# Working each feed-forward's inner width in four groups in place of two

## The chip, the cores and the metric

One core of one Trainium2 chip runs the whole kernel in one launch. The metric is the device time of one execution in microseconds (us), the median of several. In the text PE is TensorE, PEld its weight load, DVE VectorE, ACT ScalarE, POOL GpSimd, and SP the engine that only issues transfers.

## The reference

Two layers act on 512 latent tokens and 256 context tokens, width 1024. Each layer is a half-step feed-forward, a token mixer and a second half-step feed-forward, each behind a modulated norm. The context drops out after the last mixer.

```
def swiglu(y, w_in, w_out):
    a, gt = jnp.split(y @ w_in, 2, axis=-1)          # inner width 2816 = 22 chunks of 128
    return (jax.nn.silu(a) * gt) @ w_out

xl = xl + 0.5 * ml[2] * swiglu(modulate_in(xl, g[0], ml[0], ml[1]), f_in[0], f_out[0])
...                                                  # mixer: pool, conv, differential and neighbourhood attention
xl = xl + 0.5 * ml[8] * swiglu(modulate_in(xl, g[2], ml[6], ml[7]), f_in[1], f_out[1])
# modulate_in(x, g, shift, scale) = rmsnorm(x, g) * (1 + scale) + shift
# all ml, mc = silu(c) @ w_mod + b_mod : 9 x 1024 columns for each layer
```

## The kernel before

Everything is feature-major: 128 features in the partitions, 768 tokens (512 in the last feed-forward) along the free axis. A matrix product is done as three fp32r products: high part of the weight by high part of the data, low by high, high by low. The program is a list of phases (`plan_phases`). A feed-forward is `up`, `down`, `up`, `down`: an `up` phase makes one group of 11 inner chunks (`FG`), one pair of units for each chunk (slot 0 the SiLU half, slot 1 the other half, 8 k-chunks each), and stores them in `h_hi` and `h_lo`; the `down` phase behind it multiplies that group by its rows of the output weight, 8 units of 11 k-chunks in 4 pairs, and adds each to `x`. All engines walk the same list, each in its own program order, tied together by semaphores.

For each unit SP fetches the weight into `raw[s]` (L411), ACT rounds it to `w_hi[s]` (`split_hi`, L638), DVE subtracts to get `w_lo[s]` (`split_lo`, L946), PE multiplies (L1426). There are two slots s; the split for a pair is done behind the unit of the pair before it. At the end of an `up` pair DVE multiplies the halves (L1052), ACT rounds to `h_hi` (L707), DVE makes `h_lo` (L1056). At the end of a `down` unit DVE adds the scaled product to `x` (L1086); in the feed-forward's last `down` ACT also squares (L644) and DVE sums the squares (L988).

Into these pairs the modulation product for later is spread, one block of 256 columns for one pair (`plan_mod_blocks`): POOL fetches `mod_raw` (L472), DVE multiplies and accumulates it (`mod_block`, 16 instructions, L962 and L964) at the start of its pair, POOL rounds the sum to `mod_hi` (L480) and `mod_lo` (L482), and PE adds it up over partitions at the end of the pair (`mod_reduce`, L1434), waiting for `mod_lo`:

```
pe.wait_ge(sems["mod_parts"], b - (MOD_FIRST - 1))
```

Then DVE stores it (`mod_finish`, L972 to L978). The pair's own DVE work stands behind `mod_block` in program order.

The last pair of a feed-forward (`run_last`, `down_last`) is worked in two passes: first 512 tokens of both units, then the other 256. Between them, at a third of the way through the second pass's first unit, PE reduces the squares (`norm_reduce`, L1443), so that root, reciprocal (L993) and the next phase's normalised `y` can start for the first 512 tokens while the second pass runs:

```
if s == 0 and k == p.kc // 3:
    norm_reduce(p.tokens, 0)
```

Of the kernel before, what the change touches and what calls it, by code (L numbers as in the profile page):

```python
# [37 lines left out]
DC = D // P  # L38
F = 2816
FC = F // P  # L40
FG = FC // 2
N_MOD = 9
GRID_W = 64
GRID_H = LAT // GRID_W
# [49 lines left out]
def plan_phases():  # L94
    out, unit = [], 0

    def add(name, layer, half, group, pairs, kc, tokens):
        nonlocal unit
        p = Phase(name, layer, half, group, pairs, kc, tokens, unit)
        if out:  # L100
            out[-1].next_kc = kc
        out.append(p)
        unit += 2 * pairs

    for layer in range(LAYERS):
        last = layer == LAYERS - 1
        for half in range(2):
            tokens = LAT if last and half == 1 else TOK
            for group in range(2):
                add("up", layer, half, group, FG, DC, tokens)  # L110
                add("down", layer, half, group, DC // 2, FG, tokens)
            if half == 0:
                add("mix_in", layer, half, 0, Z_UNITS // 2, DC, TOK)
                add("mix_out", layer, half, 0, DC // 2, DC, LAT if last else TOK)
    return out
# [5 lines left out]
def plan_mod_blocks():  # L121


    out, block = [], MOD_FIRST
    for p in PHASES:
        n = min(p.pairs - p.after_norm, MOD_ALL - block) if p.name in ("up", "down") else 0
        out.append((block, n))
        block += n
    return out
# [84 lines left out]
def trunk(nc, xT, cond, w_mod, b_mod, gains, g_final, w_up, w_down, w_in, w_out, pool_w, conv_pw,  # L214
# [12 lines left out]
        return nc.alloc_sbuf_tensor_at(name, shape, dtype, offset=at)  # L227

    x = place("x", [P, DC, TOK])
    raw = [place(f"w_raw{s}", [P, FG, P]) for s in range(2)]  # L230
    w_hi = [place(f"w_hi{s}", [P, FG, P], F32R) for s in range(2)]
    w_lo = [place(f"w_lo{s}", [P, FG, P], F32R) for s in range(2)]
    at_mod = cursor[0]
    mod_raw = place("mod_raw", [P, DC, MOD_COLS])
    rope_t = place("rope_t", [P, 4, LAT], at=at_mod)
# [142 lines left out]
    with nc.Block() as block:  # L378


        @block.sync
        def _(sp):
            def load(dst, src, name="inputs"):
                sp.dma_start(dst, src).then_inc(sems[name], 16)

            load(cvec[:, :, :], cond, "cond")
            load(mod_bias[:, :, :], b_mod)
            load(x[:, :, :], xT, "x_in")
            load(gain[:, :, :], gains)
            load(gain_f[:, :], g_final)  # L390
            load(ident[:, :], consts[0])
            load(pairsum[:, :], consts[1])
            load(backward[:, :], consts[2])
            load(mask[:, :, :], masks)
            load(cvecs[:, :, :, :], conv_vec)
            load(ctaps[:, :, :, :], conv_taps)
            load(sub_g[:, :], subln)
            load(lam_rows[:, :, :, :], lam_in.partition_broadcast(P))

            def source(p, i, s):  # L400
                if p.name == "up":
                    return w_up[p.layer, p.half, p.group * FG + i, s]
                if p.name == "down":
                    return w_down[p.layer, p.half, p.group, 2 * i + s]
                return (w_in if p.name == "mix_in" else w_out)[p.layer, 2 * i + s]

            def fetch(p, i, s, wait=True):

                if wait:
                    sp.wait_ge(sems["split_lo"], 2 * i + (p.first + s - 1))  # L410
                sp.dma_start(raw[s][:, 0:p.kc, :], source(p, i, s)).then_inc(sems[raw_loaded[s]], 16)  # L411

            def stack_heads(layer):

                scored = scores_before(layer)
                per_head = diff_scores(layer) // HEADS
                for h in range(HEADS):
                    if h % 2 == 0:

                        sp.wait_ge(sems["qk_hi"], 4 * layer + h + 2)  # L420
                        sp.wait_ge(sems["qk_lo"], 4 * layer + h + 2)
                    if h == 1:

                        sp.wait_ge(sems["conv_pw"], WC * (layer + 1))
                    if h >= 2:

                        sp.wait_ge(sems["scores"], scored + (h - 1) * per_head)
                    if h == 2:

                        sp.wait_ge(sems["stacked1"], 16 * 12 * (2 * layer + 1))  # L430
                    for s in range(2):
                        c = h // 2
                        rows = slice(DIFF_DH * ((2 * h + s) % 4), DIFF_DH * ((2 * h + s) % 4) + DIFF_DH)
                        nq = TOK if layer < LAYERS - 1 else LAT
                        parts = {"q_hi": qk_hi[c][rows, 0:nq], "q_lo": qk_lo[rows, c, 0:nq],
                                 "k_hi": qk_hi[WC + c][rows, :], "k_lo": qk_lo[rows, WC + c, :]}
                        for tile, names in ((stacks[h][s], ("q_hi", "q_hi", "q_lo")), (stacks[h][2 + s], ("k_hi", "k_lo", "k_hi"))):
                            for r, name in enumerate(names):
                                src = parts[name]
                                n = nq if name[0] == "q" else TOK  # L440
                                sp.dma_start(tile[DIFF_DH * r:DIFF_DH * r + DIFF_DH, 0:n].bitcast(F32), src.bitcast(F32)).then_inc(sems[f"stacked{h % 2}"], 16)

            for p in PHASES:
                if p is PHASES[0]:
                    for s in range(2):
                        fetch(p, 0, s, wait=False)
                if p.name == "mix_out":
                    for s in range(2):
                        fetch(p, 0, s)
                    stack_heads(p.layer)  # L450
                start = 1 if p is PHASES[0] or p.name == "mix_out" else 0
                with loop(sp, start, p.pairs) as i:
                    for s in range(2):
                        fetch(p, i, s)
            for half, (a, b, _) in enumerate(halves(LAT)):
                sp.wait_ge(sems["final"], DC * (half + 1))
                sp.dma_start(out[:, :, a:b], o_final[:, :, a:b]).then_inc(sems["out_stored"], 16)
            sp.wait_ge(sems["out_stored"], 32)
# [3 lines left out]
        def _(pool):  # L462
# [143 lines left out]
            for n_phase, (p, (b0, n)) in enumerate(zip(PHASES, MOD_PLAN)):  # L606
                if p.name == "mix_in":
                    mixer(p.layer, b0)

                    pool.wait_ge(sems["rope_done"], p.layer + 1)  # L610
                if n and b0 < fetched:
                    round_mod(b0)
                    b0, n = b0 + 1, n - 1
                if n:
                    with loop(pool, b0, b0 + n) as b:
                        fetch_mod(b)
                        round_mod(b)
                if p.name == "mix_out" or p.name == "down" and p.group == 1:
                    if n_phase + 1 < len(PHASES) and MOD_PLAN[n_phase + 1][1]:

                        fetch_mod(MOD_PLAN[n_phase + 1][0])
                        fetched = MOD_PLAN[n_phase + 1][0] + 1
                    if n_phase + 1 < len(PHASES):
                        normalize(p.tokens)
# [3 lines left out]
        def _(act):  # L628
# [291 lines left out]
            for p, (b0, mods) in zip(PHASES, MOD_PLAN):  # L920
                if p.name == "up":
                    up(p, mods)
                elif p.name == "down":
                    down(p, mods, squares=p.group == 1)
                    if p.group == 1:
                        down_last(p, next_norm(p))
                elif p.name == "mix_in":
                    mix_in(p)
                    mixer(p.layer)
                else:  # L930
                    down(p, 0, squares=True)
                    down_last(p, next_norm(p))
# [3 lines left out]
        def _(dve):  # L936
# [456 lines left out]
            for p, (b0, mods) in zip(PHASES, MOD_PLAN):  # L1393
# [1 line left out]

                    up(p, b0 - p.after_norm, mods)
                elif p.name == "down":
                    down(p, b0, mods, squares=p.group == 1, gate=2 if p.half == 0 else 8)
                    if p.group == 1:
                        down_last(p, b0, mods, next_norm(p))  # L1400
                elif p.name == "mix_in":
                    mix_in(p)
# [14 lines left out]
        def _(pe):  # L1417
# [52 lines left out]
            def run(p, b0, mods, rhs_hi, rhs_lo, ready, made):  # L1470
# [42 lines left out]
                else:  # L1513
                    parts = [(a, b, with_mod, p.tokens) for a, b, with_mod in segments(p, mods)]
                for a, b, with_mod, tokens in parts:
                    if b == p.pairs and (p.name == "mix_out" or p.name == "down" and p.group == 1):
                        run_last(p, b0, with_mod, rhs_hi, rhs_lo)
                    elif b - a == 1:
                        body(a, a == 0, with_mod, tokens)
# [187 lines left out]
            for p, (b0, mods) in zip(PHASES, MOD_PLAN):  # L1707
# [9 lines left out]
                    if p.name == "up":  # L1717
                        hidden[0] += p.pairs
                else:
                    run(p, b0, mods, h_hi, h_lo, "hidden_lo", hidden[0] - FG)  # L1720
                    if p.group == 1:
                        y_made[0] += 2 * DC

            norm_reduce(LAT, 1)
# [93 lines left out]
```

## Time and profile before

| | |
|---|---|
| median of 3 runs | 3075.28 us (3058.76 to 3076.28) |
| span of the profiled execution | 3070.1 us |
| PE busy | 2898.3 us, 94% of the span |
| DVE busy | 1706.6 us, 56% |
| ACT busy | 856.2 us, 28% |
| POOL busy | 481.9 us, 16% |
| mean granted TensorE clock | 0.959 |

The span runs from the first to the last instruction of the one profiled execution. That execution's own time as the runs are timed is not recorded; the median of the runs is 5.2 us above the span. Matmul ends are modelled, so a busy PE is not proof of a PE at its peak; the starts of successive matmuls say more.

### The profile page before, as it was taken

Reading aid. Unit: us, or ns where it says so; the run is one execution under the profiler, and the core shown is the slowest. Engines: PE = TensorE matmul, PEld = TensorE weight load, DVE = VectorE, ACT = ScalarE, POOL = GpSimd, SP = SyncE. Lnnn points to the kernel's source line nnn. Section 1 sums busy time; section 2 is a strip of 40 time slices with the busy share of each in tenths; the row PEclk is TensorE's granted clock in tenths of the full one; section 3 lists DMA queues with packets and bytes.
Section 4 is the critical chain, followed back from the end, with each engine's and each line's share of the span. In section 5 each row is a group of like instructions: output and inputs, shape, how many; then the busy total and the mean of one; then the engine's idle time right before and its main releaser. Section 6 shows DMA issues by size and latency. Waiting matters only on the chain.

```text
span 3070.1 us, 39980 instructions
## 1 busy us (share of the span) xinstructions
PE 2898.3 (94%) x14770; PEld 2347.7 (76%) x14770; DVE 1706.6 (56%) x2709; ACT 856.2 (28%) x1147; POOL 481.9 (16%) x407
## 2 busy tenths in 40 slices
PE   6999999999779999999999899999998879999998
PEld 6888888877644478888888788888876744778887
DVE  7676667669663356666676772222247664533334
ACT  3221122131363332211221422112232264422222
POOL 1111112114322001211211110000004232000000
PEclk8999999999877999999999999999999979999999
DMA  5333233321220012332333232112212220123232
GB/s 199 108 124 121 99 130 115 118 77 55 61 60 7 20 50 96 130 128 92 126 125 119 69 116 70 61 55 68 71 47 90 68 64 7 55 88 102 85 98 80
DMA packets 63375, 264.95 MB, mean 86 GB/s; under 512 B 8880, under 2 KB 11824, under 8 KB 53680
## 3 DMA queue, kind: packets, MB, share of 16 engines
q1 hardware_dynamic: 50608, 180.17, 18.4%
q0 software_dynamic: 11520, 75.11, 7.5%
q10 hardware_dynamic: 1152, 8.39, 0.7%
q8 instruction: 61, 1.00, 0.1%
q14 instruction: 34, 0.28, 0.0%
HBM read 252.89 MB, written 2.10 MB: 83 GB/s over the span
## 4 chain that ended last, share of the span: by engine, by line
PE 83%; DVE 10%; ACT 4%; issue 2%; DMA 1%; POOL 0%; SPq 0%; ACTq 0%; DVEq 0%
PE ps L1426 73%; PE ps L1667 2%; DVE conv_acc L1185 2%; PE ps L1594 2%; PE ps L1622 1%; PE ps L1602 1%; DVE w_lo L946 1%; DVE rstd L993 1%; PE ps L1434 1%; DVE nmax L1290 1%; ACT e_sb L858 1%; DMA x<-in_xT 1%; ACT probs_t L872 1%; DVE mod_start_acc L1367 1%; DVE y_hi L1029 0%
## 5 line engine op out<-in xcount | busy, mean ns | idle before, releaser
L1426 PE MATMUL ps<-y_hi,w_hi 128*128 128x512 f32 (+1 forms) x3184 | 913.0, 350 | 62.2 <-DVE w_lo L946 30.2
L1426 PE MATMUL ps<-y_lo,w_hi 128*128 128x512 f32 (+1 forms) x3184 | 903.0, 347 | 0.0
L1426 PE MATMUL ps<-y_hi,w_lo 128*128 128x512 f32 (+1 forms) x3184 | 902.2, 347 | 0.0
L1426 PEld LDWEIGHTS ps<-y_hi,w_hi 128*128 128x128 f32 x3184 | 520.4, 190 | 162.7 <-issue 36.5
L638 ACT ACTIVATE w_hi<-w_raw 128x1024 fp32r<-128x1024 f32 (+1 forms) x290 | 326.5, 1127 | 1070.9 <-PE ps L1426 1070.9
L1426 PEld LDWEIGHTS ps<-y_lo,w_hi 128*128 128x128 f32 x3184 | 516.7, 190 | 83.1
L1426 PEld LDWEIGHTS ps<-y_hi,w_lo 128*128 128x128 f32 x3184 | 517.5, 190 | 80.6 <-issue 0.2
L946 DVE TENSOR_TENSOR w_lo<-w_raw,w_hi 128x1024 fp32r<-128x1024 f32 (+1 forms) x290 | 392.6, 1354 | 326.2 <-ACT w_hi L638 324.1
L964 DVE SCALAR_TENSOR_TENSOR mod_acc<-mod_raw,cact,mod_acc 128x256 f32<-128x256 f32 x896 | 360.2, 479 | 0.0
L1426 PE MATMUL ps<-h_hi,w_hi 128*128 128x512 f32 (+1 forms) x1254 | 356.3, 343 | 0.0
L1426 PE MATMUL ps<-h_lo,w_hi 128*128 128x512 f32 (+1 forms) x1254 | 354.5, 342 | 0.0
L1426 PE MATMUL ps<-h_hi,w_lo 128*128 128x512 f32 (+1 forms) x1254 | 353.9, 342 | 0.0
L1052 DVE TENSOR_TENSOR hid_buf<-act_buf,ps 128x768 f32<-128x768 f32 (+1 forms) x88 | 78.1, 887 | 380.0 <-PE ps L1426 380.0
L1086 DVE SCALAR_TENSOR_TENSOR x<-ps,gates,x 128x512 f32 (+1 forms) x116 | 69.9, 637 | 343.9 <-PE ps L1426 343.6
L480 POOL TENSOR_TENSOR mod_hi<-mod_acc,ones_r 128x512 fp32r<-128x512 f32 x64 | 106.8, 1669 | 980.8 <-DVE mod_acc L964 980.8
L1426 PEld LDWEIGHTS ps<-h_hi,w_hi 128*128 128x128 f32 x1254 | 204.1, 188 | 31.7 <-issue 0.7
L1426 PEld LDWEIGHTS ps<-h_hi,w_lo 128*128 128x128 f32 x1254 | 203.1, 188 | 31.7 <-issue 0.7
L1426 PEld LDWEIGHTS ps<-h_lo,w_hi 128*128 128x128 f32 x1254 | 203.1, 188 | 31.0
L702 ACT ACTIVATE act_buf<-ps 128x768 f32<-128x768 f32 (+1 forms) x88 | 66.7, 758 | 513.7 <-PE ps L1426 513.6
L1290 DVE TENSOR_REDUCE nmax<-ps 128x1 f32<-128x768 f32 (+1 forms) x120 | 99.7, 846 | 128.2 <-PE ps L1602 99.2
L600 POOL TENSOR_TENSOR sq<-x,rstd 128x256 f32<-128x256 f32 x48 | 44.7, 946 | 744.4 <-DVE rstd L993 707.5
L858 ACT ACTIVATE e_sb<-ps,nmax 128x768 f32<-128x768 f32 (+1 forms) x120 | 97.7, 815 | 146.0 <-DVE nmax L1290 126.1
(161 smaller groups left out, 2241.3 us busy)
## 6 DMA issues: line engine op xcount, KB each, us to landing
w_raw<-in_w_up SPq DMA_DIRECT2D x176, 512.0 KB, 3.5
mod_raw<-in_w_mod POOLq DMA_DIRECT2D x64, 1024.0 KB, 5.2
w_raw<-in_w_down SPq DMA_DIRECT2D x64, 704.0 KB, 4.1
w_raw<-in_w_in SPq DMA_DIRECT2D x36, 512.0 KB, 3.5
mod_start<-in_w_mod ACTq DMA_DIRECT2D x8, 1024.0 KB, 22.1
w_raw<-in_w_out SPq DMA_DIRECT2D x16, 512.0 KB, 3.5
stack<-qk_hi SPq DMA_DIRECT2D x48, 96.0 KB, 2.1
band<-in_rpb POOLq DMA_DIRECT2D x16, 224.0 KB, 6.8
```

The costliest lines, as they stand in the source:

```text
L480: pool.tensor_tensor(mod_hi[:, :, :], mod_acc[:, :, :], ones2, ALU.mult).then_inc(sems["mod_rounded"], 1)
L638: act.activation(w_hi[s][:, 0:kc, :], raw[s][:, 0:kc, :], ACT.Copy).then_inc(sems["split_hi"], 1)
L702: act.activation(act_buf[:, 0:n], slot[0][:, 0:n], ACT.Silu).then_inc(sems["slot_free0"], 1)
L858: act.activation(e_sb[:, e, keys], slot[s][:, keys], ACT.Exp, bias=nmax[:, e:e + 1], accum_out=esum[:, e:e + 1]).then_inc(sems["exp"], 1)
L946: dve.tensor_tensor(w_lo[s][:, 0:kc, :], raw[s][:, 0:kc, :], w_hi[s][:, 0:kc, :].bitcast(F32), ALU.subtract).then_inc(sems["split_lo"], 1)
L964: ins = dve.scalar_tensor_tensor(mod_acc[:, tok, :], mod_raw[:, k, :], c, mod_acc[:, tok, :], ALU.mult, ALU.add)
L1052: dve.tensor_tensor(hid_buf[:, 0:n], act_buf[:, 0:n], slot[1][:, 0:n], ALU.mult).then_inc(sems["slot_free1"], 1)
L1086: ins = dve.scalar_tensor_tensor(x[:, 2 * i + s, lo:hi], slot[s][:, lo:hi], gates[:, k, bass.ds(2 * i + s, 1)], x[:, 2 * i + s, lo:hi], AL ...
L1185: ins = dve.scalar_tensor_tensor(conv_acc[c][:, 0:conv_out], src, w, conv_acc[c][:, 0:conv_out], ALU.mult, ALU.add)
L1290: dve.tensor_reduce(nmax[:, e:e + 1], slot[s][:, keys], AX_X, ALU.max, negate=True).then_inc(sems["neg_max"], 1)
L1426: mm = pe.matmul(slot[s][:, at:at + b - a], w[s][:, k, :], r[:, k, a:b], start=(k == 0 and n == 0), stop=(k == kc - 1 and n == 2))
L1594: mm = pe.matmul(slot[s][:, a:b], z[rows, q, at:at + P], z[rows, key, a:b], start=True, stop=not (band and a == 0))
```

## The change

The 22 inner chunks of each feed-forward are worked in groups of 6, 5, 6 and 5: `up(6) down(6) up(5) down(5) up(6) down(6) up(5) down(5)`. The `up` phases together make the same 22 chunks. Each `down` phase still has 8 units in 4 pairs, now of 6 or 5 k-chunks, and there are four of them for a feed-forward, so `x` is updated four times in place of twice. The weight buffers go from 11 to 8 chunks, `h_hi` and `h_lo` from 11 to 6; the `down` weight is fetched as a slice of its old layout. The plan of modulation blocks gives each `down` phase one block, in its first pair, where before each of its 4 pairs had one; the blocks left over go to later `up` phases. The tests for "last group" follow.

```
-FG = FC // 2
+GROUPS = (6, 5, 6, 5)
+GROUP_AT = (0, 6, 11, 17)
+DOWN_AT = (0, 6, 0, 6)
+FG = max(GROUPS)
...
-            for group in range(2):
-                add("up", layer, half, group, FG, DC, tokens)
-                add("down", layer, half, group, DC // 2, FG, tokens)
+            for group, chunks in enumerate(GROUPS):
+                add("up", layer, half, group, chunks, DC, tokens)
+                add("down", layer, half, group, DC // 2, chunks, tokens)
...
-        n = min(p.pairs - p.after_norm, MOD_ALL - block) if p.name in ("up", "down") else 0
+        n = {"up": p.pairs - p.after_norm, "down": 1}.get(p.name, 0)
+        n = min(n, MOD_ALL - block)
...
-    raw = [place(f"w_raw{s}", [P, FG, P]) for s in range(2)]
-    w_hi = [place(f"w_hi{s}", [P, FG, P], F32R) for s in range(2)]
-    w_lo = [place(f"w_lo{s}", [P, FG, P], F32R) for s in range(2)]
+    raw = [place(f"w_raw{s}", [P, DC, P]) for s in range(2)]
+    w_hi = [place(f"w_hi{s}", [P, DC, P], F32R) for s in range(2)]
+    w_lo = [place(f"w_lo{s}", [P, DC, P], F32R) for s in range(2)]
...
                 if p.name == "down":
-                    return w_down[p.layer, p.half, p.group, 2 * i + s]
+                    at = DOWN_AT[p.group]
+                    return w_down[p.layer, p.half, p.group // 2, 2 * i + s, :, at:at + p.kc]
...
-                    down(p, b0, mods, squares=p.group == 1, gate=2 if p.half == 0 else 8)
-                    if p.group == 1:
+                    down(p, b0, mods, squares=p.group == len(GROUPS) - 1, gate=2 if p.half == 0 else 8)
+                    if p.group == len(GROUPS) - 1:
...
-                    run(p, b0, mods, h_hi, h_lo, "hidden_lo", hidden[0] - FG)
+                    run(p, b0, mods, h_hi, h_lo, "hidden_lo", hidden[0] - p.kc)
```

## Rows read from the trace of the kernel before

**Rows 1.** Page, the chain that ended last, shares of the span.
```profile
PE 83%; DVE 10%; ACT 4%; issue 2%; DMA 1%; POOL 0%; SPq 0%; ACTq 0%; DVEq 0%
```

**Rows 2.** Chain in time (start us, us, what): last `up` pair into `down`.
```profile
239.87 16.80 PE ps L1426 x96
...
257.13 23.10 PE ps L1426 x132
```

**Rows 3.** Timeline of VectorE (start, us) from the end of `up`.
```profile
256.71 0.96 DVE L1052 TENSOR_TENSOR hid_buf<-act_buf,ps 128x768 f32<-128x768 f32 x1 [4.63 <-PE ps L1426]
258.12 1.62 DVE L946 TENSOR_TENSOR w_lo<-w_raw,w_hi 128x1408 fp32r<-128x1408 f32 x1 [0.46 <-ACT w_hi L638]
259.67 0.95 DVE L1056 TENSOR_TENSOR h_lo<-hid_buf,h_hi 128x768 fp32r<-128x768 f32 x1
...
262.79 5.62 DVE L964 SCALAR_TENSOR_TENSOR mod_acc<-mod_raw,cact,mod_acc 128x256 f32<-128x256 f32 x14
268.72 1.14 DVE L1086 SCALAR_TENSOR_TENSOR x<-ps,gates,x 128x512 f32<-128x512 f32 x2 [0.30 <-PE ps L1426]
```

**Rows 4.** Timeline of GpSimd and VectorE behind two modulation blocks.
```profile
268.51 1.03 POOL L480 TENSOR_TENSOR mod_hi<-mod_acc,ones_r 128x512 fp32r<-128x512 f32 x1 [13.63 <-DVE mod_acc L964]
269.62 1.29 POOL L482 TENSOR_TENSOR mod_lo<-mod_acc,mod_hi 128x512 fp32r<-128x512 f32 x1
...
361.66 1.42 DVE L946 TENSOR_TENSOR w_lo<-w_raw,w_hi 128x1024 fp32r<-128x1024 f32 x1 [0.79 <-ACT w_hi L638]
...
362.07 2.16 POOL L482 TENSOR_TENSOR mod_lo<-mod_acc,mod_hi 128x512 fp32r<-128x512 f32 x1
```

**Rows 5.** Groups by line and shape, all executions: mean ns of one split.
```profile
L946 DVE TENSOR_TENSOR w_lo<-w_raw,w_hi 128x1024 fp32r<-128x1024 f32 x226 | 283.1, 1253 | 284.2 <-ACT w_hi L638 283.5
...
L946 DVE TENSOR_TENSOR w_lo<-w_raw,w_hi 128x1408 fp32r<-128x1408 f32 x64 | 109.5, 1711 | 42.0 <-ACT w_hi L638 40.5
```

**Rows 6.** Page, transfers: count, KB each, median us to landing.
```profile
mod_raw<-in_w_mod POOLq DMA_DIRECT2D x64, 1024.0 KB, 5.2
w_raw<-in_w_down SPq DMA_DIRECT2D x64, 704.0 KB, 4.1
```

**Rows 7.** Chain in time: `down` of 11 k-chunks into the next norm.
```profile
1691.26 15.40 PE ps L1426 x66
...
1707.13 1.08 PE ps L1426 x9
1708.21 1.90 PE ps L1443 x4
...
1746.15 17.08 PE ps L1426 x96
```

**Rows 8.** Chain in time: `mix_out`, 8 k-chunks, no modulation, into the next norm.
```profile
1103.90 18.91 PE ps L1426 x92
...
1124.24 2.00 PE ps L1443 x4
...
1162.27 18.41 PE ps L1426 x96
```

**Rows 9.** Timeline of TensorE: two single waits in `mix_in` phases.
```profile
718.13 1.00 PE L1426 MATMUL ps<-y_hi,w_hi 128*128 128x512 f32 x2 [2.44 <-DVE w_lo L946]
...
2347.80 0.51 PE L1426 MATMUL ps<-y_hi,w_hi 128*128 128x512 f32 x1 [2.31 <-DVE w_lo L946]
```

**Rows 10.** Windows behind those waits; PEclk is the column before DMA share.
```profile
719.00:720.00 1.00, 1.00 (x5) 0.81 (x4) 1.00 (x1) 0.00 (x0) 0.92 (x2) 0.50 0.86 172
...
721.00:722.00 1.00, 1.00 (x6) 0.86 (x5) 1.00 (x1) 0.00 (x0) 0.92 (x2) 0.74 0.02 8
...
2347.00:2349.00 2.00, 1.20 (x5) 1.01 (x6) 2.00 (x3) 0.16 (x1) 1.86 (x3) 1.00 0.14 16
```

**Rows 11.** Windows late in the first and in the second mixer's attention.
```profile
940.00:980.00 40.00, 39.21 (x85) 16.20 (x84) 9.93 (x16) 10.42 (x22) 9.79 (x7) 0.66 0.11 12
...
2580.00:2622.00 42.00, 39.35 (x138) 17.69 (x138) 15.87 (x21) 17.46 (x28) 4.40 (x3) 1.00 0.00 1
```

More of the change, by code:

```diff
@@ L401, in source @@
                 if p.name == "up":
-                    return w_up[p.layer, p.half, p.group * FG + i, s]
+                    return w_up[p.layer, p.half, GROUP_AT[p.group] + i, s]
                 if p.name == "down":
-                    return w_down[p.layer, p.half, p.group, 2 * i + s]
+                    at = DOWN_AT[p.group]
+                    return w_down[p.layer, p.half, p.group // 2, 2 * i + s, :, at:at + p.kc]
                 return (w_in if p.name == "mix_in" else w_out)[p.layer, 2 * i + s]
@@ L617, in _ @@
                         round_mod(b)
-                if p.name == "mix_out" or p.name == "down" and p.group == 1:
+                if p.name == "mix_out" or p.name == "down" and p.group == len(GROUPS) - 1:
                     if n_phase + 1 < len(PHASES) and MOD_PLAN[n_phase + 1][1]:
@@ L923, in _ @@
                 elif p.name == "down":
-                    down(p, mods, squares=p.group == 1)
-                    if p.group == 1:
+                    down(p, mods, squares=p.group == len(GROUPS) - 1)
+                    if p.group == len(GROUPS) - 1:
                         down_last(p, next_norm(p))
@@ L1397, in _ @@
                 elif p.name == "down":
-                    down(p, b0, mods, squares=p.group == 1, gate=2 if p.half == 0 else 8)
-                    if p.group == 1:
+                    down(p, b0, mods, squares=p.group == len(GROUPS) - 1, gate=2 if p.half == 0 else 8)
+                    if p.group == len(GROUPS) - 1:
                         down_last(p, b0, mods, next_norm(p))
@@ L1515, in run @@
                 for a, b, with_mod, tokens in parts:
-                    if b == p.pairs and (p.name == "mix_out" or p.name == "down" and p.group == 1):
+                    if b == p.pairs and (p.name == "mix_out" or p.name == "down" and p.group == len(GROUPS) - 1):
                         run_last(p, b0, with_mod, rhs_hi, rhs_lo)
@@ L1719, in _ @@
                 else:
-                    run(p, b0, mods, h_hi, h_lo, "hidden_lo", hidden[0] - FG)
-                    if p.group == 1:
+                    run(p, b0, mods, h_hi, h_lo, "hidden_lo", hidden[0] - p.kc)
+                    if p.group == len(GROUPS) - 1:
                         y_made[0] += 2 * DC
```

## The prediction

> **What bounds the kernel now.** I read the chain that ended last first: PE carries 83% of it [rows 1]. Next comes where in time it sits on PE. Through the feed-forwards the chain is an unbroken row of matmuls: the last `up` pair starts at 239.87, runs 16.80, and `down` starts at 257.13; the 0.46 between them is `mod_reduce`, two matmuls [rows 2]. So a change of phase costs PE nothing today, and no other engine's time counts as long as PE never waits. The number of main matmuls stays the same with the change. There is nothing of PE to win in these phases; the question is only which new waits appear. A k-chunk of one unit is 6 matmuls, 23.10/132 x 6 = 1.05 us [rows 2]; a `down` unit shrinks from 11.55 us to 6.30 (6 chunks) or 5.25 (5 chunks), and with it everything that was hidden behind a unit has half the cover.
>
> **What stays hidden.** Each feed-forward has 16 more `down` units, 64 in all, each with a fetch, two splits and an update of `x`. The elements split stay the same. By the two measured shapes of `split_lo`, 1253 and 1711 ns [rows 5], a line gives 0.95 us for 6 chunks and 0.80 for 5. An update is 1.14 [rows 3]. The next pair's split needs the end of the unit in the same slot, then update and split: 1.14 + 0.95 = 2.1 us, while PE works the other slot for 5.25 us; in the last feed-forward, with 512 tokens, for 15 x 0.233 = 3.5 us (0.233 is 15.40/66, rows of 512 columns [rows 7]). Cost nothing; were that cover gone, it would be up to 2 us for each of 64 units. The fetch gets smaller than the 4.1 us that 704 KB take [rows 6], in a period of two units, 10.5 us. At the turn from `up` to `down`, the last chunk's `h_lo` ends today at 260.62, 3.95 us behind the last matmul [rows 3]; its split shrinks by 0.67 and its wait for ACT's split (0.46) goes too, so 2.9 us. PE needs this chunk after 0.46 + 4 x 1.05 = 4.7 us of `down` at 5 chunks. Covered, with 1.8 us to spare. These turns go from 8 to 16 at no cost.
>
> **Term A: the modulation block in a `down`'s first pair.** DVE begins it only behind the `up` phase's last work. Today it ends at 262.79 + 5.62 = 268.41, 11.28 us into `down`, and GpSimd's two roundings end at 269.62 + 1.29 = 270.91, 2.5 us later [rows 3, 4]. PE's `mod_reduce` comes at the end of the pair, at 23.10, so nobody waits. After the change the block ends 1.1 us earlier (the shorter split and the wait gone, above), at 10.2, and `mod_lo` at 12.7. The pair now ends at 12 x 1.05 = 12.6 with 6 chunks and at 10.5 with 5. PE is in order: it stands at `mod_reduce` with the whole next pair queued behind it. That is 0.1 us for 6 chunks and 2.2 for 5. This is the lower bound. The upper: behind the block DVE runs the update (1.06 to the next start), then the first unit's `split_lo`, while POOL's `mod_hi` (1.03) ends and `mod_lo` starts at 1.2. So `mod_lo` meets a split that began just before it. The row of that case is the one at 362.07: behind a split begun at 361.66, `mod_lo` took 2.16 in place of 1.29, 0.87 more [rows 4]. With it the waits are 1.0 and 3.1. How many such pairs: the new plan gives layer 0 four `down` blocks in each feed-forward, and the last 14 blocks fall on 5 + 1 + 5 + 1 + 2 in layer 1, so ten: five of 6 chunks and five of 5. A is 5 x (0.1 + 2.2) = 11.5 at least and 5 x (1.0 + 3.1) = 20.5 at most. The split is a little shorter than the one at 361.66, so I take 17. The waiting split for the next unit is ready at 10.2 + 1.14 + 0.95 = 12.3, earlier than `mod_lo`: no further wait behind it.
>
> The Trainium skill, page "SBUF — State Buffer", section "Who interferes with whom", says that a VectorE instruction with two SBUF inputs and a GpSimd instruction that reads SBUF exclude each other, and that whichever starts first holds the port while the other blocks wholly. By that rule `mod_lo` would start only when the split ends, at 2.1 behind the block, and A would lie near its upper end, 18 or 19; the undisturbed 1.29 alone gives 11.5. The row with 2.16 agrees with the rule.
>
> **Term B: the last pair before a norm.** What follows the first reduction of squares takes a fixed time: from its start to the next phase's second pair it is 1708.21 to 1746.15, 37.9 us, behind a `down` of 11 chunks, and 1124.24 to 1162.27, 38.0, behind a `mix_out` of 8 [rows 7, 8]. It doesn't shrink when less matmul work is left, because root, reciprocal and the normalised `y` run on ACT and DVE. So matmul work left over after the reduction is the cover. Before: the pair starts at 1691.26, the reduction 16.95 later, the next second pair 54.9 later. After: the first pass is 30 matmuls of 0.233, 7.0 us. The squares come 1.43 behind its end (1122.81 to 1124.24 [rows 8]: update, square, sum); one third of 5 chunks is now one chunk, 3 x 0.12 = 0.36 of matmuls (0.12 is 1.08/9 [rows 7]), where 9 of them and the pair's `mod_reduce` covered it before. So the reduction starts at 8.4 and the second pair at 46.4. The work taken out of this pair is 2 x 6 x 3 x (0.233 + 0.12) = 12.7, which other pairs now do, and 0.46 of `mod_reduce`: 54.9 - 12.7 - 0.5 = 41.7 would be no loss. The loss is 4.7 us at each of three norms, 14 us. The ends: 4 (the matmul work alone, 10 chunks x 0.36 = 3.6, with a part of the 1.1 of bare wait) and 6, since the pair behind `mix_out` ran 18.41 against 17.08 [rows 7, 8]: 12 to 18. The last `down` has no norm behind it; there only 2 x 0.36 = 0.7 of cover goes, 0 to 0.7, taken whole.
>
> **Term C: the clock.** Behind a single wait of 2.44 us PE's granted clock was 0.50, the 1.2 GHz level, from 718.1 until 721 to 722, where the mean is 0.74 [rows 9, 10]: some 3.4 us at half speed, 1.7 lost. Behind one of 2.31 it stayed at 1.00 [rows 9, 10]. The five waits of 2.2 to 3.1 in A are of this size: 0 to 5 x 1.7 = 8.5. Between two rows that differ I take half, 4. The short waits of A get none.
>
> [...]
>
> **The sum.** 17 + 14 + 0.7 + 4 = 36 us on a span of 3070.1. The median of the runs is 5.2 us above the span, and their times reach 17 us below it, so I add to the median: 3075.3 + 36 = 3111, 1.2% slower. A gain has no place to come from in these phases, by rows 2; fewer modulation blocks in later `down` pairs free DVE where no one waits for it.
>
> **The rivals.**
> First: the first pair covers the block after all, because DVE reaches it earlier or GpSimd is not delayed. For it: 6-chunk pairs miss by 0.1 only. Against: 5-chunk pairs miss by 2.2, and DVE's work ahead of the block is bound by PE's last `up` unit. With A and C gone: 3075.3 + 14.7 = 3090.
> Second: the backlog doesn't end with the pair. The fetch for unit 4 starts only when unit 2 is split, at 12.3 in place of about 7.5, and then meets the 1 MB of `mod_raw`, 5.2 us [rows 6]. Two transfers one behind the other, some 8 us, would land at 20, and the split behind it at 22, where PE needs it at about 23 with 5 chunks. It decides from 1 us on; another 1 to 3 us in each of ten pairs and a full clock fall behind each gives 3121 to 3140.
> Third, on the other side: the clock in attention. Late in the first mixer the clock is 0.66 with PE busy 39.2 of 40 us, in the second 1.00 with 39.4 of 42, on the same kind of steps [rows 11]. Where PE is the limit, 40 us at 0.66 hold 27 us at half speed, so 13.6 us could be won there; I can't see what sets it except the waits that went before, and the change moves all of these in time. Won there and in as many other stretches before 980, it gives back 20 to 36, so 3075 to 3091: not slower, if it is won almost twice over. Against: it can as well be lost in the second mixer.
>
> **How the numbers follow.** The forecast (A, B and C within their bounds, 3098 to 3125) has 0.60, the first rival 0.12, the second 0.15, the third 0.10 (0.03 of it at no loss at all), and 0.03 is for a cause not seen. A measurement of this kernel tells about 1% from no change: 3106 is that line. Above it lie about four fifths of the forecast, all of the second rival: 0.63. Faster by over 1% asks for a gain that no row shows: 0.03. Within 1%: 0.34. The range leaves out the lower half of the third rival and the upper part of the second: 3089 to 3131.
>
> **What would show it.** In the profile after: PE waiting for `mod_lo` (L482) at L1434 in five first pairs of 5 chunks, 2.2 to 3.1 us each, and up to 1.0 in those of 6; `mod_lo` near 2 us there; at each of three norms, 38 us from the first norm reduction to the second pair, and 8.4 us from the start of the last pair to that reduction; no wait at other pairs of `down` or at turns into `up`. The prediction is wrong if PE waits in later pairs of `down` (for `w_lo`), if the 38 us shrink, or if the time moves in the attention, where the change does nothing.

## The result and the profile after

| | before | after |
|---|---|---|
| median of 4 runs each | 3073.11 us (3058.76 to 3076.28) | 3107.08 us (3099.52 to 3113.7) |
| span of the profiled execution | 3070.1 us | 3112.0 us (timed as 3113.7) |
| mean granted TensorE clock | 0.959 | 0.954 |

The change makes the kernel 1.35% slower: ratio 1.0135, 95% interval 1.011 to 1.016, 34 us on the medians. The forecast was 3111, in a range from 3089 to 3131. The lines of the changed kernel stand 5 below those of before: L1431 is the matmul, L1439 `mod_reduce`, L1448 `norm_reduce`, L951 `split_lo`.

The times of most kernels here, the one before included, fall on two levels some 13 us apart (3058.8, or 3071 to 3076 before; 3100, or 3113.6 after). By the traces most of this, 10 to 12 us, lies in one place, from the first `norm_reduce` ahead of the first mixer to that mixer's `mix_out`: 420 to 421 us in some executions, 430 to 432 in others, whichever kernel it is. The change does nothing there, so spans of profiled executions are compared without this stretch, as "the rest". The rest is 2638.0 us before (3070.1 less 432.1) and 2681.1 after (3112.0 less 430.9): 43.1 more. On either level alone the times differ by some 40.

The ends of this stretch, and of the same one around the second mixer, in the chain in time, first before and then after:

```profile
628.86 1.90 PE ps L1443 x4
...
1061.00 61.81 PE ps L1426 x336
...
2280.53 2.00 PE ps L1443 x4
...
2622.76 39.57 PE ps L1426 x192
```

```profile
640.61 2.00 PE ps L1448 x4
...
1071.53 61.81 PE ps L1431 x336
...
2318.78 2.00 PE ps L1448 x4
...
2664.01 39.57 PE ps L1431 x192
```

The second mixer's stretch takes 342.2 us before and 345.2 after. It isn't the change that makes the 3.0: the changed kernel took 342.2 there in a second execution (e9).

The page of the changed kernel, the chain that ended last, answers to [rows 1]:

```profile
PE 79%; DVE 13%; ACT 4%; issue 2%; POOL 1%; DMA 1%; ACTq 0%; SPq 0%; DVEq 0%; POOLq 0%
```

PE's share fell from 83 to 79%, DVE's rose from 10 to 13. Where PE gave way is in its list of waits (releaser: us in total, times, longest):

```profile
PE ps L1431 <- DVE y_lo L1026: 36.2, 23, 4.5
...
PE ps L1439 <- POOL mod_lo L487: 15.9, 10, 2.5
...
PE ps L1448 <- DVE ssq L1132: 5.7, 7, 1.1
```

The middle line isn't in the list of before at all. Ten waits are the ten first `down` pairs of term A. The others stood there with 28.5 and 2.2 us before: 7.7 and 3.5 more, which are most of term B. No new wait for `w_lo` of this kind is in the list.

One first pair of 5 chunks, in the timeline of all engines (start, us, what):

```profile
313.43 5.63 DVE L969 SCALAR_TENSOR_TENSOR mod_acc<-mod_raw,cact,mod_acc 128x256 f32<-128x256 f32 x14
...
318.97 1.14 DVE L1091 SCALAR_TENSOR_TENSOR x<-ps,gates,x 128x512 f32<-128x512 f32 x2
319.14 1.03 POOL L485 TENSOR_TENSOR mod_hi<-mod_acc,ones_r 128x512 fp32r<-128x512 f32 x1 [13.03 <-DVE mod_acc L969]
...
320.02 0.84 DVE L951 TENSOR_TENSOR w_lo<-w_raw,w_hi 128x640 fp32r<-128x640 f32 x1
320.25 1.73 POOL L487 TENSOR_TENSOR mod_lo<-mod_acc,mod_hi 128x512 fp32r<-128x512 f32 x1
...
322.04 0.51 PE L1439 MATMUL ps<-mod_hi,ones_r 128*128 128x512 f32 x1 [2.52 <-POOL mod_lo L487]
```

In the chain the `up` pair ends at 308.58 and its reduction takes 0.46, so `down` starts at 309.04, counted as in [rows 2]. The block ends at 319.06, 10.0 in; `mod_lo` begins 0.23 behind a `split_lo`, as foreseen, and ends 12.9 us in, where the 5 chunks were through at 10.5. It took 1.73 beside a split of 0.84; in [rows 4] it was 1.29 alone and 2.16 beside a split of 1.42.

Windows behind one such wait (us, PE, PEld, DVE, ACT and POOL busy, granted clock, DMA share, GB/s) answer to [rows 10]:

```profile
1412.00:1413.00 1.00, 1.00 (x3) 0.81 (x4) 0.60 (x1) 0.00 (x0) 0.46 (x1) 0.50 0.73 230
...
1415.00:1416.00 1.00, 1.00 (x5) 0.81 (x5) 0.00 (x0) 0.00 (x0) 0.00 (x0) 0.50 1.00 383
...
1418.00:1419.00 1.00, 1.00 (x7) 0.91 (x6) 0.00 (x0) 0.00 (x0) 0.00 (x0) 0.91 0.14 48
```

PE is busy throughout, yet only 3 to 5 matmuls start in a microsecond in place of 7: half the clock for 6 us behind a wait of 2.53. The same windows behind the other four 5-chunk waits lost 1.7, 1.7, 1.5 and 0.

The chain in time, the last `down` into a norm, answers to [rows 7]:

```profile
1702.85 29.01 PE ps L1431 x150
...
1733.29 2.00 PE ps L1448 x4
...
1771.33 17.07 PE ps L1431 x96
```

The x150 are two pairs of 60 (at full speed 21.0 us, here 22.0 with 1.0 of half clock) and the first pass of the last pair, 30 matmuls, 7.0. So the last pair starts at 1724.85, its reduction 8.44 later, and the second pair of the next phase 38.04 behind that. Before these were 16.95 and 37.9.

The rest's 43.1 us, put together from these rows: ten waits at `mod_reduce`, from where the reduction would have begun to where it began, 5 x 2.68 + 5 x 0.8 = 17.4; half clock behind them 1.7 + 3.1 + 1.7 + 1.5 = 8.0; three norms 3 x 4.7 = 14; the last `down` 0.66. Together 40; the other 3 us are those of the second mixer.

### The profile page after: what moved, and what is told of

The parts are those of the page before. It is cut to its first block, busy times and chain, and to the rows that moved or that the text cites. A ratio compares the mean times of both kernels' runs of the same rounds, so it can differ in the third digit from the quotient of the medians.

```text
span 3112.0 us, 40342 instructions
## 1 busy us (share of the span) xinstructions
PE 2914.4 (94%) x14734; PEld 2353.9 (76%) x14734; DVE 1775.5 (57%) x2885; ACT 870.9 (28%) x1211; POOL 480.8 (15%) x407
## 4 chain that ended last, share of the span: by engine, by line
PE 79%; DVE 13%; ACT 4%; issue 2%; POOL 1%; DMA 1%; ACTq 0%; SPq 0%; DVEq 0%; POOLq 0%
PE ps L1431 70%; PE ps L1672 2%; DVE mod_acc L969 2%; DVE conv_acc L1190 2%; PE ps L1599 2%; PE ps L1627 1%; PE ps L1607 1%; DVE w_lo L951 1%; DVE rstd L998 1%; PE ps L1439 1%; DVE nmax L1295 1%; ACT e_sb L863 1%; DMA x<-in_xT 1%; POOL mod_lo L487 1%; ACT probs_t L877 1%
## 5 line engine op out<-in xcount | busy, mean ns | idle before, releaser
L1431 PE MATMUL ps<-y_hi,w_hi 128*128 128x512 f32 (+1 forms) x3184 | 912.4, 350 | 69.4 <-DVE y_lo L1026 36.2
L1431 PE MATMUL ps<-y_hi,w_lo 128*128 128x512 f32 (+1 forms) x3184 | 905.7, 348 | 0.0
L1431 PE MATMUL ps<-y_lo,w_hi 128*128 128x512 f32 (+1 forms) x3184 | 902.8, 347 | 0.0
L1431 PEld LDWEIGHTS ps<-y_hi,w_hi 128*128 128x128 f32 x3184 | 520.5, 190 | 174.0 <-issue 45.8
L643 ACT ACTIVATE w_hi<-w_raw 128x1024 fp32r<-128x1024 f32 (+2 forms) x354 | 339.4, 960 | 1093.7 <-PE ps L1431 1093.7
L1431 PEld LDWEIGHTS ps<-y_lo,w_hi 128*128 128x128 f32 x3184 | 517.8, 190 | 82.1
L1431 PEld LDWEIGHTS ps<-y_hi,w_lo 128*128 128x128 f32 x3184 | 518.2, 190 | 80.5 <-issue 0.2
L951 DVE TENSOR_TENSOR w_lo<-w_raw,w_hi 128x1024 fp32r<-128x1024 f32 (+2 forms) x354 | 399.7, 1129 | 283.5 <-ACT w_hi L643 280.7
L1431 PE MATMUL ps<-h_hi,w_hi 128*128 128x512 f32 (+1 forms) x1242 | 349.8, 346 | 0.0
L1431 PE MATMUL ps<-h_hi,w_lo 128*128 128x512 f32 (+1 forms) x1242 | 348.9, 346 | 0.0
L1431 PE MATMUL ps<-h_lo,w_hi 128*128 128x512 f32 (+1 forms) x1242 | 347.3, 344 | 0.0
L1091 DVE SCALAR_TENSOR_TENSOR x<-ps,gates,x 128x512 f32 (+1 forms) x228 | 136.6, 634 | 361.3 <-PE ps L1431 361.3
L1431 PEld LDWEIGHTS ps<-h_hi,w_hi 128*128 128x128 f32 x1242 | 201.7, 189 | 34.4 <-issue 0.7
L1431 PEld LDWEIGHTS ps<-h_hi,w_lo 128*128 128x128 f32 x1242 | 199.9, 189 | 32.2 <-issue 0.7
L1431 PEld LDWEIGHTS ps<-h_lo,w_hi 128*128 128x128 f32 x1242 | 199.6, 189 | 31.3
```

The costliest lines, as they stand in the source:

```text
L643: act.activation(w_hi[s][:, 0:kc, :], raw[s][:, 0:kc, :], ACT.Copy).then_inc(sems["split_hi"], 1)
L951: dve.tensor_tensor(w_lo[s][:, 0:kc, :], raw[s][:, 0:kc, :], w_hi[s][:, 0:kc, :].bitcast(F32), ALU.subtract).then_inc(sems["split_lo"], 1)
L1091: ins = dve.scalar_tensor_tensor(x[:, 2 * i + s, lo:hi], slot[s][:, lo:hi], gates[:, k, bass.ds(2 * i + s, 1)], x[:, 2 * i + s, lo:hi], AL ...
L1431: mm = pe.matmul(slot[s][:, at:at + b - a], w[s][:, k, :], r[:, k, a:b], start=(k == 0 and n == 0), stop=(k == kc - 1 and n == 2))
```

## The experiments

Two theories stood against each other. The first is that of the prediction: the time is lost in two new waits, A (with C behind it) and B, and nowhere else. The second: more and smaller units cost by themselves, 64 more fetches, splits and updates and 8 more turns from `up` to `down`, and it would stay when the waits are gone. All results in one table; "rest" is the span of the profiled execution without the first mixer's stretch, less 2638.0.

| kernel | what it is | ratio to before, 95% interval | rest, us | net, us |
|---|---|---|---|---|
| the change | 6, 5, 6, 5 | 1.0135 (1.011 to 1.016) | +43.1 | +40.1 |
| e1 | block and reduction late | 1.0053 (1.0034 to 1.0071) | +16.3 | +14.6 |
| e2 | groups 6, 5, 11 | 1.0067 (1.0042 to 1.0091) | +19.2 | +16.4 |
| e3 | e1 and e2 together | 1.0008 (0.9991 to 1.0025) | +1.4 | +0.2 |
| e4 | reduction late, block early | 1.0063 (1.0041 to 1.0085) | +21.3 | +22.5 |
| e5 | a block in every `down` pair | 1.0437 (1.0406 to 1.0468) | +133.1 | +133.6 |
| e6 | before, with fewer blocks in `down` | 0.9993 (0.9977 to 1.0009) | +2.5 | +0.5 |
| e7 | e1 with groups 6, 5, 8, 3 | 1.0097 (1.0078 to 1.0115) | +25.5 | +24.3 |
| e8 | e1 with groups 11, 6, 5 | 1.0032 (1.0016 to 1.0048) | +18.5 | +16.1 |
| e9 | the change again | 1.0133 (1.0108 to 1.0157) | +39.8 | +39.7 |

"Net" is the rest without two more stretches in which the change does nothing either: the second mixer's, 342.2 to 345.2 us, and the start up to the second `up` pair, which begins at 101.6 or 101.7 us, but at 100.2 in e4, 100.3 in e5, 103.0 in e8 and 103.4 in e6. The change, profiled twice, differs by 3.3 us in the rest and by 0.4 in the net.

A ratio mixes the two levels of time as they happened to fall: of the 6 runs of e7 all lay on the upper one, of the 12 of e8 only 4. Where ratio and net rank two kernels differently, the net is what compares like with like.

### e1: the modulation block out of the short pair's way

In each `down`, DVE begins the block only behind the first unit's split, PE reduces it ahead of the last pair, and DVE stores it there.

```
+ if p.name == "down":
+     if b == p.pairs and mods:
+         mod_reduce(b0)                     # PE, ahead of the last pair
+     with_mod = False
...
  def body(i, ahead, with_mod, first):
-     if with_mod:
-         mod_block(b0 + i)
      for s in range(2):
...
-     if with_mod:
-         mod_finish(b0 + i)
+         if with_mod and s == 0:
+             mod_block(b0 + i)
...
+     if hi_i == p.pairs and mods:
+         mod_finish(b0)                     # DVE, ahead of the last pair
```

> Four groups as in the change, but in a down phase's first pair VectorE runs the modulation block behind the first unit's split in place of ahead of it, and TensorE's reduction of that block stands ahead of the phase's last pair, with the finishing step beside it. Theory of the two waits (block and norm): the ten waits at the reduction (17 us of start to start) and the half-clock stretches behind them (8 us) go, the cover lost at the three norms stays: about 15 us above the kernel before, ratio 1.005, no wait for mod_lo, and still 38 us from the norm's reduction to the second pair. Rival, a cost for each added unit, update and phase: nothing of that changes, so it stays 34 to 42 us above before, ratio 1.011 to 1.014.

Measured: 1.0053, rest +16.3, that is 26.8 less than the change (by the net 25.5, where A and C were measured at 25.4). No wait for `mod_lo` is left in PE's list. The chain in time of this kernel, a `down` of 5 chunks and the last pair before a norm:

```profile
307.61 0.46 PE ps L1439 x2
308.07 31.50 PE ps L1431 x180
339.57 0.46 PE ps L1439 x2
...
1692.98 7.01 PE ps L1431 x30
1701.42 2.00 PE ps L1448 x4
```

Three pairs of 60 in 31.50 are 10.5 us each: all at full clock, no gap ahead of the reduction. At the norm the 8.44 from 1692.98 to 1701.42 is as in the change. So A and C are gone and B stays: net +14.6 against the 14.7 of B and the last `down`. All 64 added units and all 16 turns are still in this kernel.

### e2: the last group whole again

```
-GROUPS = (6, 5, 6, 5)
-GROUP_AT = (0, 6, 11, 17)
-DOWN_AT = (0, 6, 0, 6)
+GROUPS = (6, 5, 11)
+GROUP_AT = (0, 6, 11)
+DOWN_AT = (0, 6, 0)
```

The weight buffers go back to 11 chunks with it.

> Groups of 6, 5 and 11: the last down is whole as before, the first is split; one modulation block in each down's first pair, ahead of the pair's own work, as in the change. Theory of the two waits: the norms cost nothing more than before; six waits at the reduction are left, three of 0.8 and three of 2.7 us, 10 us, with 0 to 10 us of half clock behind them: about 15 us above before, ratio 1.003 to 1.007. Rival, a cost for each added unit and phase: half of the units are added, so half of the loss, 17 to 21 us, spread over the phases and not in these waits.

Measured: 1.0067, rest +19.2. The one line of its waits that is new against before:

```profile
PE ps L1439 <- POOL mod_lo L487: 9.8, 6, 2.5
```

Six first pairs, three of each size, and behind the three longer waits the half clock took 1.7, 1.5 and 1.4 us by the windows. Counted as above that is 3 x 2.68 + 3 x 0.8 + 4.6 = 15.0 of the net 16.4. By its size alone this doesn't part the two theories, since the rest of 19.2 lies in the rival's 17 to 21 as well; the place of the waits does, and e3.

### e3: both

> Groups of 6, 5 and 11, and the modulation block and its reduction placed late as in the run with four groups. Theory of the two waits: both causes are gone, so the time is that of before within 2 us, ratio 0.999 to 1.001, with 32 more down units in it. Rival, a cost for each added unit and phase: 17 to 21 us above before, ratio 1.006.

Measured: 1.0008, within its interval no change, rest +1.4. The chain in time at the same norm:

```profile
1685.44 0.46 PE ps L1439 x2
1685.90 15.41 PE ps L1431 x66
1702.75 2.00 PE ps L1448 x4
```

The first pass is 66 matmuls again, and the reduction 16.85 behind the pair's start, as in [rows 7]. Against the kernel before, this one still has 32 more `down` units, with splits of 6 and 5 chunks. They cost nothing that can be told (net +0.2), and the second theory falls.

### e4: the reduction late, the block where the change has it

PE's reduction and DVE's storing stand ahead of the last pair, as in e1; DVE's block stays at the start of the first pair, as in the change.

> Four groups; only TensorE's reduction and the finishing step are moved ahead of the last pair of the down phase; VectorE still runs the block ahead of the first pair's own work. Theory of the two waits: the wait at the reduction goes, but the next unit's split stands behind the block on VectorE and ends 1.5 us after a pair of 5 chunks: five waits for w_lo of 1.5 us take its place, none in pairs of 6; the clock falls less often; with the norms some 23 us above before, ratio 1.007. If GpSimd's second rounding were the only cause and VectorE's order none: 15 us, as with the block late.

Measured: 1.0063, net +22.5: 7.9 above e1, 17.6 below the change. PE doesn't stand at `mod_reduce` now, but DVE's block still stands ahead of the next unit's split. PE's timeline behind a 5-chunk first pair, and PE's windows behind two such places:

```profile
318.52 0.61 PE L1431 MATMUL ps<-h_hi,w_hi 128*128 128x512 f32 x2 [1.48 <-DVE w_lo L951]
```

```profile
319.00:320.00 1.00, 1.00 (x8) 0.86 (x7) 1.00 (x3) 0.00 (x0) 1.00 (x2) 1.00 0.54 69
...
1392.00:1393.00 1.00, 1.00 (x7) 0.89 (x6) 0.98 (x2) 0.00 (x0) 0.83 (x2) 1.00 0.65 90
```

Five waits of 1.5 us for `w_lo`, 7.4 more than before in the list of waits (37.6 against 30.2), and the clock stays at 1.00 behind all five. In the change this wait was hidden inside that for `mod_lo`. So most of A and C hangs on where PE reduces; the place of the block is worth the other 8 us.

### e5: the change with the plan of before

One block for every pair of `down`, as before, on the short pairs.

```
-        n = {"up": p.pairs - p.after_norm, "down": 1}.get(p.name, 0)
-        n = min(n, MOD_ALL - block)
+        n = min(p.pairs - p.after_norm, MOD_ALL - block) if p.name in ("up", "down") else 0
```

> Four groups, but the plan of before: a modulation block in each of the four pairs of a down phase, block first, as in the kernel before. Theory of the two waits: a block is a chain of its own of about 14 us (6.2 of VectorE's products, 2.5 to 3.3 of GpSimd's roundings, 0.6 to issue, 5.2 to land), longer than a pair of 12.6 or 10.5 us, so every pair with a block waits, not the first alone: 27 pairs with a block in down phases, 2 to 5 us each, and the norms' 15 us: 80 to 140 us above before, ratio 1.026 to 1.045. If the first pair alone were the trouble, as the turn from up to down would have it, about the time of the change, ratio 1.012.

Measured: 1.0437, rest +133.1, three times the change. Its waits of PE, and POOL's timeline through two pairs of one `down`:

```profile
PE ps L1438 <- POOL mod_lo L486: 82.3, 26, 9.1
```

```profile
195.54 1.03 POOL L484 TENSOR_TENSOR mod_hi<-mod_acc,ones_r 128x512 fp32r<-128x512 f32 x1 [12.25 <-DVE mod_acc L968]
...
212.69 1.03 POOL L484 TENSOR_TENSOR mod_hi<-mod_acc,ones_r 128x512 fp32r<-128x512 f32 x1 [13.63 <-DVE mod_acc L968]
```

From block to block it takes 15.8 to 17.4 us (17.15 here), where the pair's matmuls take 10.5 or 12.6. Each pair then runs at the block's pace: 26 waits, the longest 9.1, together 82.3. The expectation had the block's chain at 14 us. What makes up the rest of the 133.1 beside the 14.7 of B and the last `down` was not counted out. A backlog this is, but not that of the second rival, which had PE wait for `w_lo` behind a late fetch: those waits are 30.2 us in nine, as before. In the change blocks can't pile up, since one for each `down` leaves three pairs without any.

### e6: the kernel before with two blocks for each `down`

```
-        n = min(p.pairs - p.after_norm, MOD_ALL - block) if p.name in ("up", "down") else 0
+        n = {"up": p.pairs - p.after_norm, "down": 2}.get(p.name, 0)
+        n = min(n, MOD_ALL - block)
```

> Two groups of 11 as before, but two modulation blocks for each down phase in place of four, in its first two pairs, the rest moved to later up phases as in the change (one for each down would leave a block of the second norm unmade). Theory of the two waits: the blocks moved cost the same there; the time is that of before within 3 us, ratio 0.999 to 1.001. Rival, the blocks moved to layer 1 make its up phases wait: 8 blocks more there, up to 1 us each, 4 to 8 us above before.

Measured: 0.9993 (0.9977 to 1.0009), rest +2.5, of which 1.8 lie ahead of the second `up` pair; net +0.5. Moving blocks to later phases neither costs nor wins anything that can be told here.

### e7: the last group smaller still

e1 with groups of 6, 5, 8 and 3 chunks, so that B is taken further.

```
-GROUPS = (6, 5, 6, 5)
+GROUPS = (6, 5, 8, 3)
...
-        n = {"up": p.pairs - p.after_norm, "down": 1}.get(p.name, 0)
+        n = {"up": p.pairs - p.after_norm, "down": int(p.group < 3)}.get(p.name, 0)
```

> Groups of 6, 5, 8 and 3, block and reduction late, no block in the last group's down: the cover of the norm is made smaller still. Theory of the two waits: with 3 chunks the reduction of squares starts 5.6 us into the last pair and the second pair 43.7, where 37.5 would be no loss: 6.2 us at each of three norms in place of 4.7, and four short waits of some 0.4 us at the turn into the 3-chunk down: 21 us above before, ratio 1.007, some 5 us above the run with four groups and the block late. If the cover didn't count but the number of groups: the same as that run.

Measured: 1.0097, rest +25.5, which is 9.2 more than e1 (by the net 9.7), where some 5 were expected. The chain in time, the turn into a `down` of 3 chunks:

```profile
609.46 0.97 DVE h_lo L1061
610.44 0.04 issue
610.48 21.31 PE ps L1431 x114
```

Here `h_lo` is in the chain: at 3 chunks the turn, which the prediction called covered at 5, is no longer so. By the list of waits PE waits for `h_lo` 2.3 us at four such turns, 0.36 at this one; two chunks less of cover, 2 x 1.05 us, against the 1.8 to spare that the prediction found at 5 chunks. At the norms the waits for `y_lo` L1026 rise from 34.7 in e1 to 39.1, which was foreseen. The waits for `ssq` L1132 rise from 5.7 to 7.0, all of it in the last `down`. There the chain of this kernel shows what the expectation left out, DVE's updates:

```profile
3067.57 0.76 DVE x L1089
...
3069.89 0.76 DVE x L1089
```

With the square and its sum an update comes every 2.3 us, while a unit of 3 chunks with 512 tokens takes 9 x 0.233 = 2.1 on PE. The three kinds of wait make 8.0 of the 9.2.

### e8: the same number of phases as e3, in another order

e1 with groups of 11, 6 and 5 chunks. Phases, units and splits are those of e3; only the whole group comes first and a group of 5 last.

> Groups of 11, 6 and 5, block and reduction late: as many phases, units and updates as with 6, 5 and 11, only the 5-chunk down stands last, ahead of the norm. Theory of the two waits: no wait for a block, but the cover lost at the norms comes back, 4.7 us at each of three: 14 to 16 us above before, ratio 1.005, as with four groups and the block late, and 8.4 us from the last pair's start to the reduction of squares, 38 from there to the second pair. If the number of units counted: the time of 6, 5 and 11, which was that of before.

Measured: 1.0032, net +16.1, against +0.2 of e3. The chain in time at the norm:

```profile
1704.26 7.01 PE ps L1431 x30
1712.70 2.00 PE ps L1448 x4
```

8.44 again. Order alone makes the difference, so B belongs to the size of the last group, not to the number of groups. B and the last `down` are 14.7 of the 16.1; 1.4 us are not placed.

### e9: the change once more

> The change itself once more, beside the run with 11, 6 and 5 on the same chip. Theory of the two waits: 17 us of waits at the reduction, 4 to 8 of half clock behind them and 15 at the norms: 34 to 42 us above before, ratio 1.011 to 1.014, and some 20 to 25 above the run with 11, 6 and 5.

Measured: 1.0133, rest +39.8. Its waits repeat those of the first time to the digit:

```profile
PE ps L1439 <- POOL mod_lo L487: 15.9, 10, 2.5
```

Half clock behind the five longer waits: 1.6, 1.4, 1.7, 1.7 and 0, together 6.4, so that A, B, C and the last `down` make 38.6 of the 39.8. The second mixer's stretch takes 342.2 here, as before.

## Why the prediction was right

**Term A.** Right in place, number and size: ten waits at `mod_reduce`, 17.4 us measured against 17. By the wait list those of 5 chunks are 2.5 and those of 6 chunks 0.7, between the bounds of 2.2 to 3.1 and 0.1 to 1.0. The estimate for `mod_lo` was a little too high (1.73 in the pair shown, where 2.16 gave the upper bound). Not counted was that the reduction itself is slower behind a wait, even at full clock:

```profile
610.42 0.51 PE L1439 MATMUL ps<-mod_hi,ones_r 128*128 128x512 f32 x1 [2.52 <-POOL mod_lo L487]
...
611.00 0.52 PE L1431 MATMUL ps<-h_hi,w_hi 128*128 128x512 f32 x2
```

From its first matmul to the next pair are 0.58 us in place of 0.46, about 1 us in ten waits, which the 17.4 leave out. e1 takes these waits away, and with them A and C.

On the split that holds up `mod_lo`, the Trainium skill, page "SBUF — State Buffer", section "Who interferes with whom", has the later of the two engines wait until the first has finished. That would have `mod_lo` run 1.29 from 320.86 and end at 322.15; it ended at 321.98, so the trace agrees within 0.2 us, while its own length, 1.73, is that of its wait and its work together.

**Term B.** Right: 38.04 behind the reduction, 8.44 ahead of it, against 38.0 and 8.4; three norms at 4.7. e3 and e8, with the same phases in another order, show that it hangs on the last group, e7 that it grows as that group shrinks. The last `down`'s 0.7 was 0.66. The prediction says that no norm stands behind it; the final one does, but its chain hangs on the last matmul, with 14.1 us from there to the end of the span both before and after.

**Term C.** This is the term of the sum that was mis-sized. The prediction took half the price, 4 us, because one wait of 2.4 us had lowered the clock in [rows 9, 10] and one of 2.3 had not. Measured were 8.0 and, the second time, 6.4. Four of the five waits lowered it in either run, one of them for 6 us in place of the 3.4 assumed. The bounds, 0 to 8.5, held.

**What was called free.** e1, e3 and e6 show it so. e1 has all the added units and turns, and B with the last `down` is all of its net; 32 more units in e3 come to 0.2 us and the moved blocks in e6 to 0.5. e7 shows where it ends, for the turn and for the updates of the last feed-forward: 3 chunks.

**The sum.** 36 on the median was forecast; 34 came on the medians, 40 on like levels. The 2 to 4 us between are C; the second mixer's 3 us in the profiled execution are none of the change's. That the medians are only 34 apart is chance: of the 4 runs behind each, 2 of the change lay on the lower level and 1 of before.

**The rivals.** The first is out: no first pair covered its block, not even of 6 chunks. The second didn't occur: of the new waits none is for `w_lo`. PE's waits for `w_lo` are 30.3 us in nine in the change, 30.2 in nine before, and as many in e5, where the blocks do pile up, with one in every pair. The third's mechanism exists but isn't the change's. The window late in the first mixer's attention of the changed kernel, beside [rows 11], and the same stretch of e1:

```profile
950.61:990.61 40.00, 39.21 (x85) 16.38 (x84) 9.93 (x16) 10.44 (x22) 10.56 (x8) 0.66 0.11 11
```

```profile
942.08:982.08 40.00, 36.03 (x112) 15.91 (x110) 13.06 (x23) 15.68 (x34) 10.87 (x7) 0.91 0.10 11
```

The changed kernel has the .66 of before. e1 has .91 and gets through 112 matmuls where the other does 85; its mixer is the 420 us one. In the same 40 us of the other traces the clock is 0.64 to 0.67 wherever the mixer takes 430 to 432, and 0.90 or 0.91 wherever it takes 420 or 421. But the kernel before, and e3, e6 and e8, show both levels in their times, so this is won or lost from run to run, 11 to 12 us and not the 20 to 36 of the prediction.

## What to carry to other kernels

When a loop's units are halved, ask of everything that was hidden behind a whole unit whether it is as long as before: here the modulation block (13 us) and the chain behind a norm (38 us) had fixed lengths, while splits, fetches and updates shrank along or had room. An engine that works in order should come to a slow side product late, behind work that it has anyway: moving one reduction from the first pair to the last gave back 18 us, moving the block 8 more. What is cut small went anywhere here but ahead of a fixed chain; put the largest piece last, and check the turns and updates again when a piece gets smaller still.

## What the runs showed of the hardware

The granted clock fell to half, the 1.2 GHz level, behind four of five waits of 2.5 us in the change, behind four of five in its second run and behind three of three in e2, and cost 1.4 to 3.1 us each time. The wait that left it at 1.00 was the same one in both runs; its window in the change:

```profile
611.00:612.00 1.00, 1.00 (x7) 0.86 (x6) 1.00 (x3) 0.13 (x1) 0.00 (x0) 1.00 0.57 225
```

It is as long as the others (2.52), and why it differs is open. Behind five waits of 1.5 us in e4 and those of 0.7 in the change the clock stayed at 1.00.

The first mixer takes 420 or 431 us with the same code, and the granted clock in its attention goes with it in all eleven traces, 0.91 and 0.66 in the two windows shown. What decides between them was not tried.
